# Feed-forward, attention and feed-forward as one program, with halo parts made at once and denominators from a column of ones

**Trace summary.** How to read it: one execution, slowest core, us unless ns; L and a number is a source line. 1 busy time by engine, 2 the same in 40 slices (tenths; PEclk the granted TensorE clock), 3 DMA queues, 4 the chain that set the end, 5 groups by cost and what they waited for, 6 DMA issues and landing times. The chain is left out here.

```text
span 2750.6 us, 62677 instructions; the slowest of 8 cores (2726.8 to 2750.6 us)
## 1 busy us (share of the span) xinstructions
PE 2099.7 (76%) x23968; PEld 1093.9 (40%) x23968; DVE 1706.3 (62%) x2358; ACT 1134.8 (41%) x1957; POOL 1057.9 (38%) x1058
## 2 busy tenths in 40 slices
PE   2477788877878772648999799357887589997994
PEld 0245455445545551213444344124544234443441
DVE  5467866777676651657853993435666578529934
ACT  3255455545545540124532342126556345323421
POOL 0235345345435442343521641421432444316523
PEclk7689889989999985779999999778999689999997
DMA  4311111111211203213444344130000034445542
GB/s 137 51 32 31 25 29 34 26 28 34 37 18 34 37 3 66 88 17 55 71 80 69 57 68 81 26 108 1 2 1 1 11 58 75 71 76 92 96 71 82
DMA packets 53124, 136.20 MB, mean 50 GB/s; under 512 B 7872, under 2 KB 7872, under 8 KB 52448
## 3 DMA queue, kind: packets, MB, share of 16 engines
q0 software_dynamic: 38320, 99.76, 22.2%
q1 hardware_dynamic: 14512, 32.43, 3.5%
HBM read 223.53 MB, written 8.39 MB: 84 GB/s over the span
## 5 line engine op out<-in xcount | busy, mean ns | idle before, releaser
L1108 PE MATMUL pp<-arena 128*128 128x512 bf16 x2816 | 626.2, 383 | 51.8 <-DVE arena L1228 38.1
L1108 PEld LDWEIGHTS pp<-arena 128*128 128x128 bf16 x2816 | 274.5, 99 | 402.1 <-issue 85.8
L1284 POOL TENSOR_TENSOR arena<-arena 128x1024 bf16<-128x1024 f32 x88 | 219.3, 2492 | 303.5 <-DVE arena L1228 151.7
L1122 PE MATMUL pp<-arena 128*128 128x512 bf16 x1408 | 308.5, 379 | 5.1 <-DVE arena L1228 2.5
L1164 ACT ACTIVATE arena<-pp,par_sb 128x1024 f32<-128x1024 f32 x176 | 211.2, 1201 | 243.0 <-PE pp L1108 240.3
L406 PE MATMUL pp<-arena 128*128 128x512 bf16 x768 | 243.2, 434 | 41.3 <-DVE arena L799 30.6
L1217 DVE SCALAR_TENSOR_TENSOR arena<-pp,par_sb,arena 128x1023 f32<-128x1023 f32 x176 | 225.1, 1279 | 77.5 <-ACT arena L1164 74.5
L1219 DVE SCALAR_TENSOR_TENSOR arena<-pp,par_sb,arena 128x1022 f32<-128x1022 f32 x176 | 225.5, 1281 | 18.4
L1122 PEld LDWEIGHTS pp<-arena 128*128 128x128 bf16 x1408 | 137.5, 98 | 172.0 <-issue 6.8
L1233 DVE COPY arena<-pp 128x512 f32<-128x512 f32 x64 | 41.2, 686 | 265.0 <-PE pp L1122 265.0
L875 DVE TENSOR_TENSOR arena<-pp,arena 128x512 bf16<-128x512 f32 x160 | 110.3, 689 | 126.5 <-PE pp L550 126.2
(11 more groups left out here) (226 smaller groups left out, 4450.4 us busy)
## 6 DMA issues: line engine op xcount, KB each, us to landing
arena<-w_up POOLq DMA_DIRECT2D x176, 256.0 KB, 4.5
arena<-w_rkv POOLq DMA_DIRECT2D x32, 768.0 KB, 6.9
arena<-w_down POOLq DMA_DIRECT2D x32, 704.0 KB, 6.5
arena<-x SPq DMA_DIRECT2D x8, 2048.0 KB, 24.0
y<-arena SPq DMA_DIRECT2D x32, 256.0 KB, 2.6
arena<-w_q SPq DMA_DIRECT2D x8, 512.0 KB, 23.6
arena<-w_o_rwkv POOLq DMA_DIRECT2D x1, 2048.0 KB, 21.5
arena<-w_kv SPq DMA_DIRECT2D x1, 2048.0 KB, 16.1
```

What stands on the lines that cost most here:

```text
L1108: ins = e.matmul(pair(hf, n)[:, g * 512:(g + 1) * 512], wup[slot(n)][:, kk, :], h[:, kk, tg * 512:(tg + 1) * 512], start=kk == 0, stop=kk ...
L1122: ins = e.matmul(down_bank(hf, oc, g), wdn[oc % 2][:, kk, :], G[:, kk, g * 512:(g + 1) * 512], start=kk == 0, stop=kk == 21)
L1284: e.tensor_tensor(G[:, i, :], cv[b], cv[b + 1], ALU.mult).then_inc(g_G, 1)
```

**Old kernel.**

| | us |
|---|---|
| three runs | 2753.44, 2758.99, 2951.06 |
| profiled execution, its own time | 2752.14 |
| span of its slowest core (core 1) | 2750.6 |
| spans of all cores | 2726.8 to 2750.6 |
| PE busy in the span | 2099.7 (76%) |
| DVE busy | 1706.3 (62%) |
| ACT busy | 1134.8 (41%) |
| POOL busy | 1057.9 (38%) |

**Computes.**

```python
def conv_ffn(x, w_up, conv_w, conv_b, w_down):
    h = x @ w_up                                   # 1024 -> 5632
    h = causal_depthwise_conv(h, conv_w, width 3) + conv_b
    a, u = jnp.split(h, 2, axis=-1)
    return (jax.nn.gelu(a, approximate=True) * u) @ w_down     # 2816 -> 1024

# layer 1's mixer: 16 query heads on 4 key heads, 64 wide, window of 128 tokens
s = einsum(q, keys of this block and the one before) * 64 ** -0.5, masked
m = maximum(max(s), sink)
p = exp(s - m)
denom = sum(p) + exp(sink - m)
o = (p / denom) @ v
out = o @ w_o
```

**Modification.** The three stages become one program, `tail(k)`, with one queue per engine from the first feed-forward to the last.

- The opening of the attention moves into the last down phase of layer 0: squares, statistic, norm and scaling of token group 0 stand after down step 5. w_q and w_kv come in 24 pieces of 256 KB through two small buffers, loaded by SP and folded by ACT: 16 in up steps 26 to 41 of half 1, 8 in down steps 0 to 3.
- Norm and update of layer 0's last half move into the attention's opening and its first eight steps.
- Norm and scaling of layer 1's first half move into the last 16 attention steps and behind them; PE goes from the last out-projection straight to layer 1's first up step, and the last post statistic stands behind that step. w_up's first four loads are issued at step 49.
- Halo: `halo_parts` makes all 44 channels' parts with four instructions per layer, and a step adds one of two elements.
- Denominators: the values get a 65th column of ones (0 for no key), so the weighted product holds the sum of p as well; the accumulators go. DVE makes all 64 copies of the transposes; the out-projection's copies go from DVE to ACT; a sink is added by one matmul instead of two; the last down phase of a half 1 uses two PSUM pairs instead of three.

The diff, cut to what the prediction speaks of:

```diff
...
-def ffn(k, l):
+def tail(k):
...
+                e.matmul(banks[x], k.identb, (amask0 if b == 0 else amask).unsqueeze(1).to_broadcast([128, 2, 256]), start=True, stop=False)
+                e.matmul(banks[x][:, :, 0:1], k.onesb, skz[:, 4 * u + x:4 * u + x + 3:2].unsqueeze(2), start=False, stop=False)
...
+        def weighted(i):
+            b, u = i // 4, i % 4
...
+            for hh in range(4):
+                x, j = hh // 2, hh % 2
+                kv = (u // 2) * 2 + x
+                out = k.bank(BO, (2 * j + x) * 65, (2 * j + x + 1) * 65)
+                e.matmul(out, PT[i % 2][:, hh, 0, :], vz[:, (b - 1) % 10, kv, :], start=True, stop=False)
+                ins = e.matmul(out, PT[i % 2][:, hh, 1, :], vt[:, b % 10, kv, :], start=False, stop=True)
+            ins.then_inc(p_o, 1)
...
+        def layer(l):
...
+                    up(l, hf, n)
+                    if l == 1 and hf == 0 and n == 0: post_stat(3)
+                    if hf == 0 and n in (n0 + 8, n0 + 16): pre_stat(l, 1 + (n - n0) // 8)
...
+                    if l == 0 and hf == 1 and oc == 5: att_stat(0)
...
+        pre_stat(0, 0)
+        pre_stat(0, 1)
+        layer(0)
+        att_keys(0, 0)
+        down_stat(0, 1, 7)
+        att_keys(0, 1)
+        for j in range(2):
...
+            if s == NB - 7: pre_stat(1, 0)
+            if s == NB: pre_stat(1, 1)
+        for oc in range(8):
+            out_proj(3, oc)
+        layer(1)
...
+        def softmax(i):
+            w.wait_ge(v_mx, i + 1)
+            w.wait_ge(p_PT, i - 1)
+            for hh in range(4):
+                ins = e.activation(Pb[i % 2][:, hh, :], S[i % 2][:, hh * 256:(hh + 1) * 256], AF.Exp, bias=nm[i % 4][:, hh:hh + 1])
+            ins.then_inc(a_P, 1)
...
+        def out_copy(p, oc):
...
+            e.activation(o[:, oc, :], k.bank(6 + oc % 2), AF.Copy).then_inc(a_wo, 1)
...
+        def stage(i):
...
+            w.wait_ge(d_stg[i % 2], 16 * (i // 2 + 1))
...
+                out, gain = wkv[:, i - 16, :], k.pcol(21, i - 16)
...
+                    if l == 0 and hf == 1 and 26 <= n < 42: stage(n - 26)
...
+                    if l == 0 and hf == 1 and oc < 4:
+                        stage(16 + 2 * oc)
+                        stage(17 + 2 * oc)
...
                                    ALU.mult, ALU.mult).then_inc(v_fh, 1)
...
+        def conv(l, hf, n):
...
             w.wait_ge(a_cv, N + 1)
...
             else:
-                m = l * 44 + n
-                ins.then_inc(v_c2, 1)
-                w.wait_ge(v_c2, m + 1)
-                e.scalar_tensor_tensor(C[:, 0:2], halo[:, ch, :], cw(0, ch), C[:, 0:2], ALU.mult, ALU.add).then_inc(v_c3, 1)
-                w.wait_ge(v_c3, m + 1)
-                e.scalar_tensor_tensor(C[:, 0:1], halo[:, ch, 1:2], cw(1, ch), C[:, 0:1], ALU.mult, ALU.add).then_inc(v_cv, 1)
-
-        def down_copy(hf, oc, g):
+                w.wait_ge(v_hc, 4 * l + 4)
...
+
...
+            w.wait_ge(v_cv, 44 * 2 * l + 44)
+            e.tensor_tensor(hc[:, :, 0], halo[:, :, 0], cwa(l, 0), ALU.mult).then_inc(v_hc, 1)
+            e.tensor_tensor(hx, halo[:, :, 1], cwa(l, 1), ALU.mult).then_inc(v_hc, 1)
+            e.tensor_tensor(hc[:, :, 1], halo[:, :, 1], cwa(l, 0), ALU.mult).then_inc(v_hc, 1)
+            w.wait_ge(v_hc, 4 * l + 3)
+            e.tensor_tensor(hc[:, :, 0], hc[:, :, 0], hx, ALU.add).then_inc(v_hc, 1)
...
+        def weighted(i):
+            b, u = i // 4, i % 4
+            O = k.bank(BO, 0, 260).rearrange("p (j x f) -> p j x f", j=2, x=2)
+            w.wait_ge(p_o, i + 1)
...
+            w.wait_ge(v_rd, i + 1)
...
+                            ALU.mult).then_inc(v_o, 1)
...
+        layer(0)
...
+        e.tensor_copy(skz[32:33, :], skf[32:33, :]).then_inc(v_ini, 1)
+        for g in range(2):
+            att_keys(0, g)
+        for i, c in enumerate((0, 1, 3, 5, 7)):
+            att_queries(0, c)
+            if i > 0:
+                update(0, 1, 0, 2 * i - 2)
+                update(0, 1, 0, 2 * i - 1)
+        att_scaled(1)
...
+            if 1 <= s <= NB: turn_p(s - 1)
+            if 2 <= s <= NB + 1: weighted(s - 2)
+            if s < 8: update(0, 1, 1, s)
...
+                if l == 0:
...
+        for c in range(8):
+            scaled(1, 1, c)
+        layer(1)
...
-        w.wait_ge(v_dx, 16 * (2 * l + 2))
...
+            if t == 3 and l == 1:
+                for n in range(4):
+                    up_load(1, 0, n)
...
+        for i in range(24):
+            w.wait_ge(a_stg, i - 1)
+            src = d["w_q"][:, i // 2, (i % 2) * 512:(i % 2 + 1) * 512] if i < 16 else d["w_kv"][:, i - 16, :]
+            e.dma_start(out=stg[i % 2], in_=src).then_inc(d_stg[i % 2], 16)
...
```

More of the change, by code:

```diff
@@ L1133, in down_stat @@
                 e.matmul(k.bank(6 + g), k.onesb, osq[q % 4], start=oc == 0, stop=oc == 7).then_inc(p_ds, 1)
[L1135 to L1143, removed]
-                if oc > 0: down_stat(hf, oc - 1)
-        down_stat(1, 7)
@@ L1464, in scores @@
                 e.matmul(banks[x], k.identb, (amask0 if b == 0 else amask).unsqueeze(1).to_broadcast([128, 2, 256]), start=True, stop=False)
-                for part in range(2):
-                    e.matmul(banks[x][:, :, 0:1], k.identb, skb[:, part, 4 * u + x:4 * u + x + 3:2].unsqueeze(2), start=False, stop=False)
+                e.matmul(banks[x][:, :, 0:1], k.onesb, skz[:, 4 * u + x:4 * u + x + 3:2].unsqueeze(2), start=False, stop=False)
             for j in range(2):
@@ L1686, in dve @@
-            if 1 <= t <= 3 and 8 <= l <= 15: update(t - 1, l - 8)
-            if t < 2 and l == 15: scaled(t + 2)
-        for oc in range(8):
-            out_copy(3, oc)
-        for oc in range(8):
-            update(3, oc)
-        w.wait_ge(v_xx, 32)
-    def pool(e, w):
-        def squares(n):
+                    att_keys(t + 1, 0)
+                    att_keys(t + 1, 1)
+                if l == 1: att_queries(t + 1, 0)
+                if l in (7, 9, 11, 13): att_queries(t + 1, l - 6)
@@ L1713, in out_norm @@
[L1713 removed]
+            e.tensor_tensor(sq[oc], o[:, oc, :], o[:, oc, :], ALU.mult).then_inc(g_osq, 1)
+        def out_norm(p, oc):
             w.wait_ge(a_pr, p + 1)
             w.wait_ge(g_osq, 8 * p + 8)
[L1716 to L1721 removed]
@@ L1723, in pool @@
+        for n in range(5):
+            up_load(0, 0, n)
+        for c in range(8):
+            e.tensor_tensor(sqs(0, 1, c), X(1, c), X(1, c), ALU.mult).then_inc(g_fsq, 1)
+        layer(0)
+        w.wait_ge(p_dn, 16)
+        e.memset(kT[:, :, 0:128], 0.0)
+        e.memset(vz[:, 9, :, 0:64], 0.0)
+        e.memset(vt[:, :, :, 64:65], 1.0)
+        e.memset(vz[:, :, :, 64:65], 1.0).then_inc(g_ini, 1)
+        att_squares(1)
+        for oc in range(8):
+            normed(0, 1, 0, oc)
         for j in range(2):
-            values(0, j)
@@ L1725, in pool @@
-        squares(1)
+            att_values(0, j)
+        for oc in range(8):
+            normed(0, 1, 1, oc)
         for s in range(NB + 3):
             t, l = s // 16, s % 16
+            if s == 8:
+                w.wait_ge(v_dx, 24)
+                e.dma_start(out=wo, in_=d["w_o_attn"][:, :, :]).then_inc(d_woa, 16)
             if t < 3 and l == 1:
-                values(t + 1, 0)
-                values(t + 1, 1)
+                att_values(t + 1, 0)
+                att_values(t + 1, 1)
@@ L1763, in build @@
         rwkv_out(k)
-        ffn(k, 0)
-        attention(k)
-        ffn(k, 1)
+        tail(k)
     return nc
```

716 lines of the change are left out of this document (373 added, 343 removed).

**Effect.** The kernel now needs 5.7% less time.

The changed kernel is faster: two runs took 2601.17 and 2602.87 us against 2753.44 to 2758.99 before, a ratio of 0.9433 (95% interval 0.9395 to 0.947). The profiled execution took 2601.17 us with a span of 2599.6, so it stands against the 2752.14 of before with its 2750.6.

The account below looks back on a forecast made before the run. It saw PE and DVE both holding the second feed-forward half, and PE idle in the seams and attention loop. Gains 57 + 30 + 36 + 20 = 143 from 2752.1 give 2609, plus 4 to the median: 2613 us, range 2570 to 2662.

Parts of the forecast that it names:

- seam 1: From layer 0's last down matmul to the attention's first maximum: 107.6 us falls to 50.6, a gain of 57.
- the halo: Second feed-forward half of both layers: one addition replaces two small DVE instructions, gain 20 us, bounds 6 and 38.
- seam 2: From the last out-projection's end to layer 1's ninth up step's matmuls: 71.8 us falls to 35.8, a gain of 36.
- the loop: The 64-step attention loop: no accumulator reads, all transposes' copies on DVE; gain 30 us, bounds 7 and 40.
- the casts: Attention's opening: sink casts on DVE wait until POOL pauses, 19.5 us after the last down matmul, delaying the key copies.
- Rival A: Sink casts get in between POOL's instructions: the attention's opening wins 73 us, first maximum at about 34, 2597; chance 0.2.
- light steps: Twelve attention steps, six early and six late: 4.14 us each falls to DVE's chain of 2.67, winning 17.6.
- query steps: 21 attention steps with one more DVE copy: about 4.0 us each falls to 3.36, 0.6 each, 12.6 in all.
- Costed at nothing: Weight folds and pieces, two PSUM pairs in the last down phase, 65th column, fewer sink matmuls: no cost in the sum.
- rival C: Down phase: w_q and w_kv pieces arrive late, keys wait 170 us, 2783, slower; chance 0.04.
- B: Waits only change owner: the attention loop wins 7 us, the halo 6, so 2650; chance 0.17.
- D: Some wait holds early steps until engines meet; both seams keep their time, loop and halo win 50, 2706; chance 0.06.

**Why the prediction was right, and where it was not.**

The forecast, 2613 us in 2570 to 2662, is 11 us from the runs, and by luck nearer than its terms deserve: seam 1 and the halo came out 12 and 26 us better, seam 2 another 2, the loop 19 worse, and 12.5 us of losses stood in no term.

- **Seam 1, the casts: wrong.** I took 8.47 us as what a cast does beside a run of POOL work, because operation and neighbour were the same. The condition was the load that POOL had issued just ahead (the row begins 0.44 us before the squares, beside that issue), and the change has none there. Rival A was right about the casts (0.2), and its 2597 is nearer to the runs than my 2613; but its 34 us were 38.5, since I gave the scaling its old 4.9 us without looking at what POOL does beside it in the new order. The row of the updates, 1.6 us each beside normalizations, was the warning, and I had used it for the updates alone.
- **Seam 2: right.** 33.6 us against 35.8; PE runs through at a clock of 1.00, and my 2.4 us for waits were 0.2. POOL was no bound. Part of the gain was paid in the loop, by the statistics below.
- **The halo: the cause right, its price wrong.** 45.6 us for a term of 20 and a bound of 38. "Part of the wait moves, so half" was the step that failed. Part did move, onto the addition, but a wait that moves costs nothing until DVE is the bound again: of DVE's 159.2 us in the run with the pair put back, 38.4 are the pair, and with 44 additions even at 0.5 us in its place 143 are left, some 12 below PE's 154.5. The row of 472 ns was a mean over 0.22 and 1.74 us, and nearly all of the loss stood in 19 steps, which a sum over the half does not show. The bound was too low as well, since it counted only the waits whose releaser was named L1228.
- **The loop, light steps: wrong.** The term of 17.6 us for twelve steps came out as nothing: the steps of the first sixteen, without keys and projections, went from 23.9 us for six to 25.1, and the last eight from 31.4 to 30.8. The chain of four was right but not the whole step: I had left out the update L1656 that the six late ones carry anyway, and the 24 VectorE instructions that the change moves into these steps and behind them, which stand in the diff. The held update (5 us, shown by moving the load; without it the first six took 19.7) and the statistics at the lower clock (6.3 us for my 3.8) came on top.
- **The loop, the rest: right in part.** Five query steps of the second sixteen went from 19.9 us to 18.2, 0.3 each where I had 0.6: four take 3.31 to 3.44, near my 3.36, but the fifth stayed at 4.7. The one with a statistic went from 6.95 to 4.2, the step with a post statistic from 6.64 to 5.47 (1.2 for my 1.3), and out-projection steps from 5.08 to 5.03.
- **Costed at nothing:** the folds and pieces of w_q and w_kv delayed no key (rival C is out), and two PSUM pairs were enough: the down steps are 9.9 us apart as before. The attention's statistic in the down phase was not nothing: 1.7 us.
- **Rivals B and D.** B's number for the loop, 7, is nearer to the 10.6 than mine, but not by its reason: undoing either part costs time, and TensorE's waits in the loop end with the exps, not with DVE's copy. Its number for the halo, 6, is out. D is out: both seams closed.

**What to carry to other kernels.**

When a change moves work into a stretch, write down every engine's whole sum for a step of that stretch, with what stood there already and what is moved in, before calling the step shorter; and a term for two small instructions is found from the busy sums of the two engines that compete for the bound, not from half of the waits. Before a mean goes into a sum, look at its single instructions: one of 0.47 us was 0.22 in most steps and 1.74 in seven. When a row shows an operation that takes ten times its work, look at what the neighbouring engine did just before, not only beside it: the cause may not travel with the operation.

**What the hardware showed that I had not expected.**

The load of w_o_attn, issued by POOL directly ahead of a run of its instructions, held a DVE instruction on SBUF operands until the whole run had ended: 8.47 and 6.90 us beside eight squares of 1.0 us, on all eight cores alike, and 6.37 us even for a single column. Without the issue, or with the issue behind the run, the same instructions take 0.90 to 1.28 us. DVE instructions that read PSUM went on at their own length beside such a run (0.68 us for a copy at 1781.92 in the changed kernel).

The smaller loads of w_up show the same in places. In the two halves 1 of the kernel before, on its slowest core, all 16 DVE instructions on SBUF operands that began beside such an issue with one POOL instruction right behind it lasted until that one had ended, like the 1.74 us above; with none behind, none was held. But an issue ahead does not always do it. At the start of layer 0's feed-forward a scaling (L1210) at 1237.38 took 4.00 us, to the end of eight squares behind such loads; at the start of layer 1's the same scaling, beside squares in the same place, took 0.92 at 2202.27 and went between them. No run moved the loads of w_up. Nor does a run part the issue from the transfer that it starts, which goes on beside the squares (DMA share 0.98 from 1781.40 to 1789.50 in the changed kernel): either may be what holds, and what inside POOL decides it stays open.
